# Woven attention and recurrence: inverse turned by transposes, level products over four array parts, values as stationary operand, sample-state sums in other slots

### What is the reference?

```python
# attention: 8 query heads in G=2 groups of R=4, head size 64; three branches
o_c = einsum('bcgrn,bngd->bcgrd', softmax(q kc), vc)   # compressed blocks
o_s = einsum('bcgrk,bckgd->bcgrd', softmax(q ks), vs)  # selected (here all keys)
o_w = einsum('bcgrk,bkgd->bcgrd', softmax(q kw), vw)   # window (here all keys)
out = gate0 * o_c + gate1 * o_s + gate2 * o_w
# recurrence: 8 heads, state S of 64 x 64 each
sa = S @ a_t
S = S * w_t + sa b_t + v_t k_t
y = S @ r_t
```

### Which lines change?

- The turned inverse TT of a level is made by four 128 x 128 transposes of T; before, a product per head and half made it. Only n = 32 keeps the product. The masked start of TT on VectorE goes.
- The level products X and T put head parity on one axis of the array and the half of the 128 rows on the other, and spread their results over two PSUM banks, half of each. Before, a half read and wrote the same rows, in one bank.
- X gets the identity added at every level (one more VectorE operation); at n = 32 T makes its first half alone.
- In the attention, the values are the stationary operand and the probabilities stream, so the result comes out transposed. The row sums come from the exponential itself. The share of a unit (gate over sum) is made on VectorE, transposed on TensorE and copied by ScalarE; VectorE multiplies by it and adds into the output. The transposes of the mixed rows go.
- The four sums of the sample state are taken in units 0, 3, 8 and 11.
- One transpose of token rows moves from step 4 to step 5, and `chunk_l` is one group of 16 products over four parts.

```diff
+SAMPLE_SUMS = (0, 3, 8, 11)
...
             def values(i):
                 qt, r, v = units[i]
-                ps = open_(f"o{i}", 7)
                 for g in range(G):
                     eng.wait_ge(*at(f"pts{i}g{g}"))
-                    for j in range(qt + 1):
-                        mm(ps[:, g * 65:(g + 1) * 65], ptb[:, 2 * (i % 2) + g, j * P:(j + 1) * P], vaug[:, j, v, g, :], start=(j == 0), stop=(j == qt))\
+                ps = open_(f"o{i}", 7)
+                for j in range(qt + 1):
+                    for g in range(G):
+                        mm(ps[g * HD:(g + 1) * HD, 0:P], vaug[:, j, v, g, :], ptb[:, 2 * (i % 2) + g, j * P:(j + 1) * P], start=(j == 0), stop=(j == qt))\
                             .then_inc(pe.done, pe.tick(f"o{i}"))
...
+            def share_turned(i):
+                eng.wait_ge(*at(f"share{i}"))
+                ps = open_(f"shr{i}", 7)
+                turn_(ps[:, 0:P], share[:, i % 2, :], P)\
...
+            QUADS = [(2 * k + u, q) for k in range(4) for q, u in ((0, 0), (1, 1), (0, 1), (1, 0))]
...
             def times_l(c, n):
                 eng.wait_ge(*at(f"Ts{c}_{n // 2}"))
-                ps = open_(f"X{c}_{n}", 2)
                 if n < 64:
+                    ps = open_two(f"X{c}_{n}", 2)
                     for j, q in QUADS:
-                        mm(side(ps[q, block_column(j)], n, 0), LNs[c % 2][q, j, q], side(Tc[q, block_column(j)], n, 0), start=True, stop=True)\
+                        own = ROWS[q]
+                        mm(side(ps[ROWS[j % 2], in_product(j, q)], n, 0), LNs[c % 2][own, j, own], side(Tc[own, block_column(j)], n, 0), start=True, stop=True)\
...
+            def inverse_turned(c, n):
+                ps = open_(f"TT{c}_{n}", 1)
+                for k in range(4):
+                    turn_(ps[:, k * P:(k + 1) * P], Tc[:, k * P:(k + 1) * P], P)\
...
             def next_inverse(c, n):
                 eng.wait_ge(*at(f"Xs{c}_{n}"))
                 eng.wait_ge(*at(f"TTs{c}_{n // 2}"))
+                ps = open_two(f"T{c}_{n}", 0)
                 for j, q in QUADS:
...
+                    if n == 32 and q:
+                        continue
+                    held = ROWS[j % 2]
+                    mm(side(ps[ROWS[q], by_half(j)], n, 0), TTc[held, in_turned(j, q)], side(Xc[held, in_product(j, q)], n, 0), start=True, stop=True)\
...
+            def inverse_32_turned(c):
+                ps = open_two(f"TT{c}_32", 2)
...
                     if s < 6:
                         times_l(c, LEVELS[s])
+                        if s < 5:
+                            inverse_turned(c, LEVELS[s] // 2)
...
                     turned(i, 0)
-                    if s == 1 and c:
-                        mixed_turn(c - 1)
...
                     if s < 5:
                         next_inverse(c, LEVELS[s])
+                        if s == 4:
+                            inverse_32_turned(c)
...
+                    share_turned(i)
                     turned(i, 1)
                     if i + 1 < len(units):
                         scores(i + 1)
                     values(i)
...
+            def turned_kept(c, n):
                 eng.wait_ge(*at(f"TT{c}_{n}"))
...
+                eng.activation(TTc, bank(f"TT{c}_{n}"), ACT.Copy)\
...
                     exp_unit(i)
+                    if s < 5:
+                        turned_kept(c, LEVELS[s] // 2)
...
+            def share_unit(i):
...
+                eng.wait_ge(*at(f"p{i}g1"))
+                of = st[:, 16 + 2 * (i % 2):18 + 2 * (i % 2)]
+                eng.reciprocal(of, of)\
...
+                tt(share[:, i % 2, :].rearrange("p (g n) -> p g n", g=G), of.unsqueeze(2).to_broadcast([P, G, HD]), gate[:, qt, :].rearrange("p (g r n) -> p g r n", g=G, r=R)[:, :, r, 1 + v:2 + v].to_broadcast([P, G, HD]), ALU.mult)\
...
+                tt(part[:, i % 2, :], bank(f"o{i}")[:, 0:P], share_t[:, i % 2, :], ALU.mult)\
...
+                tt(mixed, mixed, part[:, i % 2, :], ALU.add)\
...
             def level_masked(c, i, n):
-                if i:
-                    eng.wait_ge(*at(f"TT{c}_{n // 2}"))
-                    eng.memset(side(Xc, n, 1), 0.0)\
...
+                tt(blocks(Xc, n, 0), blocks(across(2), n, 0), mask(level[:, 1 + i, :], n, 0), ALU.mult)\
...
+                tt(blocks(Xc, n, 0), blocks(Xc, n, 0), mask(identc[:, :], n, 0), ALU.add)\
...
-            start_tt(0)
...
+                    share_unit(i)
...
-                            start_tt(c + 1)
...
-                    if i in (6, 12, 18, 24):
+                    if i in SAMPLE_SUMS:
```

More of the change, by code:

```diff
@@ L202, in build @@
         level_w = Place(over.at)(6 * P).rearrange("p (i n) -> p i n", i=6)
-        level1T_w = Place(over.at + 6 * P)(P)
         kTd = over(2 * NB * 257).rearrange("p (v b n) -> p v b n", v=2, b=NB)
@@ L209, in build @@
         kn_end = new.at
-        oq = Place(new.at - 2 * QT * P)(2 * T).rearrange("p (i r g d) -> p i r g d", i=2, r=R, g=G)
+        over = Place(new.at - 2 * QT * P)
+        share, share_t, part = (over(2 * P).rearrange("p (i n) -> p i n", i=2) for _ in range(3))
         dkn = new(256, NB)
@@ L760, in place, with across @@
         def place(h):
-            return h // 4 * 4 + h % 2 * 2 + h // 2 % 2
+            return h
+        def across(which):
+            return psum[:, :, :].rearrange("p b n -> p (b n)")[:, which * 512 + 256:which * 512 + 768]
         @block.tensor
@@ L1161, in values @@
                 qt, r, v = units[i]
-                ps = open_(f"o{i}", 7)
                 for g in range(G):
                     eng.wait_ge(*at(f"pts{i}g{g}"))
-                    for j in range(qt + 1):
-                        mm(ps[:, g * 65:(g + 1) * 65], ptb[:, 2 * (i % 2) + g, j * P:(j + 1) * P], vaug[:, j, v, g, :], start=(j == 0), stop=(j == qt))\
+                ps = open_(f"o{i}", 7)
+                for j in range(qt + 1):
+                    for g in range(G):
+                        mm(ps[g * HD:(g + 1) * HD, 0:P], vaug[:, j, v, g, :], ptb[:, 2 * (i % 2) + g, j * P:(j + 1) * P], start=(j == 0), stop=(j == qt))\
                             .then_inc(pe.done, pe.tick(f"o{i}"))
[L1169 to L1174, removed]
+            def share_turned(i):
+                eng.wait_ge(*at(f"share{i}"))
+                ps = open_(f"shr{i}", 7)
+                turn_(ps[:, 0:P], share[:, i % 2, :], P)\
+                    .then_inc(pe.done, pe.tick(f"shr{i}"))
             def rows_of_tokens(w, c, fixed=None):
@@ L1195, in chunk_products @@
                             .then_inc(pe.done, pe.tick(f"{name}{c}{hg}{i}"))
-            def chunk_l(c, turn_of):
-                AR, BH, KH = factors_in(c)
[L1200 to L1209, removed]
@@ L1211, in _, with open_two, by_half @@
-            QUADS = [(j, slice(q * HD, (q + 1) * HD)) for j in range(NH) for q in range(2)]
+            def open_two(name, first):
+                open_(f"{name}u", first)
+                open_(name, first + 1)
+                return across(first)
+            ROWS = [slice(q * HD, (q + 1) * HD) for q in range(2)]
+            def by_half(j):
+                return slice(j % 2 * 256 + j // 2 * HD, j % 2 * 256 + (j // 2 + 1) * HD)
+            QUADS = [(2 * k + u, q) for k in range(4) for q, u in ((0, 0), (1, 1), (0, 1), (1, 0))]
@@ L1213, in block_column, with chunk_l, in_product @@
+            def chunk_l(c):
+                AR, BH, KH = factors_in(c)
+                ps = open_two(f"l{c}", 0)
+                for j, q in QUADS:
+                    own, rows, f = ROWS[j % 2], ROWS[q], j // 2
+                    mm(ps[rows, by_half(j)], AR[own, f, rows], BH[own, f, rows], start=True, stop=True)\
+                        .then_inc(pe.done, pe.tick(f"l{c}"))
             def block_column(j):
                 return slice(j * HD, (j + 1) * HD)
+            def in_product(j, q):
+                return slice(q * 256 + j // 2 * HD, q * 256 + (j // 2 + 1) * HD)
@@ L1223, in times_l @@
                             .then_inc(pe.done, pe.tick(f"X{c}_{n}"))
                 else:
+                    ps = open_(f"X{c}_64", 2)
                     for j in range(NH):
@@ L1227, in times_l @@
                             .then_inc(pe.done, pe.tick(f"X{c}_64"))
+            def inverse_turned(c, n):
+                ps = open_(f"TT{c}_{n}", 1)
+                for k in range(4):
+                    turn_(ps[:, k * P:(k + 1) * P], Tc[:, k * P:(k + 1) * P], P)\
+                        .then_inc(pe.done, pe.tick(f"TT{c}_{n}"))
             def next_inverse(c, n):
-                first = n == LEVELS[0]
-                tb = open_(f"T{c}", 0) if first else psum[:, 0, :]
-                ttb = open_(f"TT{c}", 1) if first else psum[:, 1, :]
                 eng.wait_ge(*at(f"Xs{c}_{n}"))
                 eng.wait_ge(*at(f"TTs{c}_{n // 2}"))
+                ps = open_two(f"T{c}_{n}", 0)
                 for j, q in QUADS:
[L1237 to L1240, removed]
+                    if n == 32 and q:
```

(113 more changed lines are left out.)

32 lines of the change are left out of this document (7 added, 25 removed).

### What did one profiled run look like?

The page is one execution under the profiler, slowest core; times in us unless marked ns, Lnnn a source line. Parts: engine busy times, 40 slices in busy tenths (PEclk is TensorE's granted clock), DMA queues, the critical chain, the costliest instruction groups (busy, mean ns, idle before and its releaser), DMA issues.

```text
span 1169.7 us, 22223 instructions
## 1 busy us (share of the span) xinstructions
PE 1057.5 (90%) x9628; PEld 977.8 (84%) x9628; DVE 577.4 (49%) x931; ACT 378.6 (32%) x637; POOL 228.8 (20%) x292
## 2 busy tenths in 40 slices
PE   5958999896889869898996799999999999999976
PEld 5957898775778758787884799999999999999976
DVE  5238766445154655475348655444544442232273
ACT  5324435324223224243444233222322221220431
POOL 8587642261000220040000130000000000010200
PEclk9978999998678979899997799999999999999988
DMA  6512345441030100100140123232323223222211
GB/s 207 131 41 74 110 145 181 154 139 46 1 82 2 38 2 2 38 3 1 39 109 5 42 86 107 74 109 73 109 73 109 77 96 100 91 81 99 73 36 74
DMA packets 85876, 89.43 MB, mean 76 GB/s; under 512 B 12302, under 2 KB 81108, under 8 KB 84884
## 3 DMA queue, kind: packets, MB, share of 16 engines
q1 hardware_dynamic: 78740, 65.21, 18.6%
q0 software_dynamic: 5872, 16.49, 4.6%
q10 hardware_dynamic: 1168, 6.32, 1.4%
HBM read 78.72 MB, written 11.37 MB: 77 GB/s over the span
## 4 chain that ended last, share of the span: by engine, by line
PE 73%; DVE 14%; POOL 6%; issue 4%; ACT 2%; POOLq 1%; DVEq 0%; ACTq 0%
PE psum L889 43%; PE psum L786 5%; PE psum L921 3%; PE psum L1166 3%; PE psum L1240 2%; PE psum L1246 2%; PE psum L1122 2%; PE psum L1014 1%; PE psum L1194 1%; PE psum L1222 1%; PE psum L1453 1%; PE psum L1111 1%; POOL arena L588 1%; POOL XR L591 1%; DVE w_lo L1996 1%
## 5 line engine op out<-in xcount | busy, mean ns | idle before, releaser
L889 PE MATMUL psum<-x_hi,w_hi 128*128 128x260 f32 x832 | 235.7, 283 | 5.9 <-DVE w_lo L1996 5.9
L889 PE MATMUL psum<-x_lo,w_hi 128*128 128x260 f32 x832 | 236.4, 284 | 0.0
L889 PE MATMUL psum<-x_hi,w_lo 128*128 128x260 f32 x832 | 236.1, 284 | 0.0
L889 PEld LDWEIGHTS psum<-x_hi,w_hi 128*128 128x128 f32 x832 | 158.0, 190 | 6.4 <-DVE w_lo L1996 6.3
L889 PEld LDWEIGHTS psum<-x_hi,w_lo 128*128 128x128 f32 x832 | 157.6, 189 | 0.0
L889 PEld LDWEIGHTS psum<-x_lo,w_hi 128*128 128x128 f32 x832 | 157.0, 189 | 0.1
L1996 DVE TENSOR_TENSOR w_lo<-ring,w_hi 128x2048 fp32r<-128x2048 f32 (+1 forms) x42 | 94.1, 2241 | 112.9 <-ACT w_hi L1497 112.9
L1497 ACT ACTIVATE w_hi<-ring 128x2048 fp32r<-128x2048 f32 (+1 forms) x42 | 78.3, 1865 | 109.9 <-PE psum L889 109.3
L786 PE MATMUL psum<-ident,arena 128*128 128x128 f32 (+3 forms) x396 | 71.4, 312 | 31.7 <-ACT arena L1792 17.4
L889 PE MATMUL psum<-act_lo,w_hi 128*128 128x260 f32 x352 | 99.7, 283 | 0.0
L889 PE MATMUL psum<-act_hi,w_lo 128*128 128x260 f32 x352 | 99.4, 282 | 0.0
(11 more groups left out here) (422 smaller groups left out, 2226.1 us busy)
## 6 DMA issues: line engine op xcount, KB each, us to landing
ring<-in_w_gate SPq DMA_DIRECT2D x11, 1024.0 KB, 5.3
ring<-in_w_up SPq DMA_DIRECT2D x11, 1024.0 KB, 5.4
ring<-in_w_down SPq DMA_DIRECT2D x8, 1024.0 KB, 4.9
ring<-in_w_in SPq DMA_DIRECT2D x12, 512.0 KB, 5.5
rwkv_factors<-arena ACTq DMA_DIRECT2D x4, 1024.0 KB, 6.8
ring<-in_cmp_w SPq DMA_DIRECT2D x4, 1024.0 KB, 6.3
ring<-in_w_ple_gate SPq DMA_DIRECT2D x4, 1024.0 KB, 5.0
ring<-in_w_in SPq DMA_DIRECT2D x3, 1056.0 KB, 5.5
```

Of the source, the lines that this page charges most:

```text
L889: mm(pss[h][:, 0:hi - lo], w[:, k, j * P:(j + 1) * P], x[:, k0 + k, lo:hi], start=(start and k == 0 and i == 0), stop=(stop and last))\
```

### What were the times without the change?

| | before |
|---|---|
| median of 3 runs | 1172.07 us (1170.66 to 1173.11) |
| profiled execution | 1171.59 us, span 1169.7 us |
| TensorE busy | 1057.5 us, 90% |
| VectorE busy | 577.4 us, 49% |
| ScalarE busy | 378.6 us, 32% |
| GpSimd busy | 228.8 us, 20% |
| woven stage | from about 342 to 618 us |
| granted TensorE clock, whole span | 0.933 of full speed |

### What happened to the run time?

Change in run time: -2.5%.

The changed kernel takes 1144.91 us (median of four runs, 1136.24 to 1145.59) against 1172.59 us; the ratio is 0.975, 95% interval 0.9702 to 0.9798. Three of the four runs took about 1145 us at a mean granted clock of 0.921 or 0.922, and one took 1136.24 us at 0.934. The profiled execution (1145.06 us) has a span of 1143.2 us, 26.5 us less than before. The long dense stretch of the chain that ends last begins at 688.61 us and not at 714.93 us, so nearly all of the gain lies ahead of it; 24.2 us of it lie between the scores of unit 0 and those of unit 31.

What follows compares the result with a forecast made beforehand. The prediction took TensorE's in-order issue in the woven stage to mostly set the end. Values 20, inverse 10, four parts 5 and block change 10, minus 3 and 8, gave 34 us less: 1172 to 1138 us, range 1112 to 1162.

Steps and rivals of the forecast that it cites:

- Values as stationary operand: Attention's value products in the woven stage: 320 fall from 116 to 54 ns each, about 20 us less.
- what TensorE issues mostly sets the end: Woven stage, about 342 to 618 us: TensorE works in order, seldom waits, and its issued work mostly sets the end.
- the chain of the last block: Maximum, exponentials and turned inverse's copy precede the next level product; TensorE waits; within the 8 us taken off.
- The inverse: Level products: whole transposes and half a first product save 10 us; four array parts counted 5, 20 if all halved.
- The change of block: First block change, where TensorE waits 11.21 us: masked copies go and sums move away, 10 us less.
- The losses: 32 share transposes cost 3 us; VectorE operations within SBUF, partly under GpSimd's work, and last block's chain cost 8 us.
- The other side: Each of 32 units waits 2.5 us more; 80 us outweigh 45 gross gain, about 1207 us; slower given 0.06.
- The move of the sums: Sample-state sums leave the first block change; counted with the removed masked copies as 10 us less there.

### Why was the prediction right, and which of its terms were off?

**The main cause.** The gain is the recurrence's part: the turned inverse by whole transposes, level products over four array parts, and no masked start of the transpose on VectorE. Alone it made the kernel 24.1 us faster (1148.1 against 1172.2 us; its four executions lay between 1142.9 and 1152.7 us). The attention's part alone gave about 4 us. Both together, with the sample-state sums left in their old slots (units 6, 12, 18 and 24), gave 36.9 us (1135.35 us). The new slots (0, 3, 8 and 11) then cost 9.6 us of that, which leaves the measured 1144.9 us. That cost goes with the clock: three of the four executions of the changed kernel took about 1145 us at a mean clock of 0.921 or 0.922, and the one at 0.934 took 1136.2 us, as much as with the old slots. What decides between the two no run shows.

**The time.** Forecast were 1138 us, 1112 to 1162; measured 1144.9 us. The direction and the size hold, but as a sum of terms that missed on both sides: one too high, one much too low, and one with the wrong sign in part. That they add up to within 7 us is partly luck.

**Values as stationary operand, counted as 20 us: the step that failed.** The size of the product was right: 16 products take 0.85 us in place of 1.86, 53 ns each as read from a product of that form. What failed is the sentence ahead of it, that what TensorE issues mostly sets the end; the chain of the last block was named, but priced within 8 us for all that the change costs besides. With only the attention changed, the last block's units went from 7.23 to 7.02 us although their products shrank by 1.01 us: TensorE then waited 0.67 us for the exponential, ahead of which stand the mask, the maximum (1.22 us) and the unit's own scores. In the second block, at the full clock in both kernels, units 10 to 14 did not gain at all (40.3 us before, 40.4 us with it). On top of the recurrence's part, units of the last block gained nothing (6.2 us without it, 6.3 us with it). The whole kernel gained more on top of it, 1148.1 to 1135.35 us, yet in the profiled executions the time at the lower clock also fell there, from 80 to 55 us; how much of the 12.8 us belongs to either stays open.

**The inverse, counted as 10 us and 5 for four parts: too low.** At the full clock a level product fell from 1.02 to 0.56 us, and issuing the same products on two parts at a time brought it to 0.81 us and the kernel to 13.3 us more (1148.7 against 1135.4 us, both with the sums in their old slots), 6.4 us of which are two units at a clock of 0.50 and 0.55. So what was counted as 5 us was worth 7 to 13 us even against two parts with the new layout. No run took the whole transposes alone.

**The change of block, counted as 10 us: right at the place, but for two reasons of unequal worth.** The unit at the first change fell by 13.1 us, from 19.7 to 6.6 us. With the sums left in the old slots it fell to 12.1 us: 7.6 us came without the move, and 5.5 us from it. At the other two changes, where GpSimd has no work, it fell from 11.6 to 6.6 and from 11.9 to 6.8 us, which the sum had left out; the recurrence's part alone brought the last of them to 7.0 us. Together the three gave some 23 us. The sum counted the wait and not the clock. Before, TensorE waited 2.76 us at the last change, behind the masked copies (2.09 us of VectorE) and others, and its clock then stood at 0.50 of full speed, where the first level's two products took 1.97 and 1.95 us. Now it waits 1.12 us, the clock stays full, and the one product that is left takes 0.67 us. Of the 5.2 us there, 1.6 are the wait and some 3 the products.

**The losses, counted as 3 and 8 us: the kind was named and the size missed.** The 3 us for 32 transposes of the shares are about right: one takes 0.11 us. The chain of the last block came as foretold: the second level product waits 0.80 us for ScalarE's copy of the turned inverse, which comes after both exponentials. The prediction saw GpSimd's work under units 0 to 11 and priced it, with the chain of the last block, at 8 us. With that work cut to one column of 64 the kernel takes 1122.6 us, so it costs some 22 us where it lies. It acts in two steps. VectorE's addition with two inputs in SBUF takes 2.33 us under it and 0.42 us elsewhere, and TensorE's weight loads wait 3.01 us for it (1.10 us with the work cut). And the clock is at 0.54 of full speed over units 1 to 4, which take 38.0 us; with the sums in their old slots the same units had 0.74 and took 25.5 us. Of these 12.5 us TensorE idled for 4.2 and was busy for 8.3 with as many instructions. At the lower level the level product takes 0.94 us again.

**The other side.** The way to a slower kernel that the prediction named, 2.5 us more of waiting in each of the 32 units, came near in two units behind the new sums: TensorE idled for 3.4 us in unit 1 and for 3.5 us in unit 9, and for 1.2 us at most in units 2, 4 and 10, whose delay is the clock's. In the last block the waits of a unit add up to some 2.2 us (0.76 for the copied probabilities, as long as before; 0.66 for the exponential; 0.80 for the copy of the turned inverse), but they stand where 2.3 us of weight loads had gone (5.95 to 3.66 us a unit).

**The move of the sums** to units 0, 3, 8 and 11 was counted as help. It is help at the first change of block and harm elsewhere: alone, in the kernel before, it made the kernel 28.8 us slower (1201.0 us), with 138 us at the lower clock in place of 51. Why the clock stayed down so long in that run, from about 449 to 500 us, while TensorE was busy for nearly all of it, stays open.

### What carries over to other kernels?

A product that shrinks pays only as far as nothing else stands ahead of the engine's next instruction: follow one unit through scores, maximum, exponential and transpose before a saving is multiplied by its count. Work of GpSimd on full SBUF tiles belongs under stretches in which VectorE reads PSUM or nobody waits for it, and slots for it are to be tried on their own. Give small products over array parts different row halves, columns and PSUM banks, and price them at both levels of the clock.

### What did the runs show of the hardware?

- The clock can cost more than the waits. In the kernel with the sums alone moved, units 11 to 14 took 56.8 us at a granted clock of 0.55, and 33.2 us at 1.00 in the kernel before, with the same instructions. Just before it fell, TensorE had waited 0.78 us for VectorE and was busy for 1.35 of 2 us.
- A VectorE addition with both inputs in SBUF (128x256) took 2.33 and 2.18 us beside a GpSimd operation of 2.34 us that had begun before it, and ended 0.28 us after it both times; elsewhere it took 0.42 us. One with an input in PSUM kept its 0.41 us.
- 32 instructions of 64 x 64 with 32 columns take 1.02 us when two row halves write one bank, 0.81 us on two parts with a bank for each half, and 0.56 us over four parts; at the lower clock the last one takes 0.94 us. Between the first two figures banks and layout changed together.
- A row sum taken from the exponential is not free. The groups of the changed kernel show it as an operation of its own, 0.20 us each and 12.5 us of ScalarE in all:

```profile
L1805 ACT ACTIVATION_READ_ACCUMULATOR arena<-psum,arena 128x1 f32 x64 | 12.5, 196 | 0.0
```
